# Local attention on one core: values as weights in two column tiles, and the mask added by products of the identity on TensorE

### What does this kernel compute?

```python
# SEQ = 1024 positions, CTX_LEN = 256, 8 query heads over 2 key heads, HEAD_DIM = 64
# BLOCK = 128, WINDOW = 128
def latent_window_attention(q, k, v, kc, vc, sink):
    nb = L // BLOCK
    kb, vb = band(k), band(v)          # each block with the block before and behind
    s_loc = einsum('bnqgrd,bnkgd->bngrqk', qb, kb) * scale
    s_ctx = einsum('bnqgrd,bcgd->bngrqc', qb, kc) * scale
    valid = (abs(i_pos - j_pos) <= WINDOW) & (j_pos >= 0) & (j_pos < L)
    s_loc = where(valid, s_loc, -inf)
    p = softmax(concatenate([s_loc, s_ctx, s_sink], axis=-1))   # the sink has no value
    o = einsum('bngrqk,bnkgd->bnqgrd', p_loc, vb) + einsum('bngrqc,bcgd->bnqgrd', p_ctx, vc)
    return o.reshape(B, L, N_Q_HEADS * dh)
```

### What does the change do?

Three things change in `window_attention`.

First, the mask. `side` and `eye` are copies of the window mask and of the identity in the type fp32r, made by ScalarE at the stage's start. After the score products of a bank TensorE adds the mask by a product of the identity with the mask's half, accumulated on the scores (L1085). The additions on VectorE are gone.

Second, the weighing. The values of a head, 64 columns, are now the stationary operand, and the transposed weights move, 128 columns. The two heads stand in the two column halves of the array (`tile_position`), so the outcome has channels along partitions: head m on 0 to 63, head m+4 on 64 to 127. The reciprocals are needed in the same form, so they are made before the weighing (`invert`) and spread over partitions by a product of `inv`, broadcast to 64 columns, with the identity (L1112). VectorE copies the spread reciprocals to SBUF (L1207) and multiplies (L1208) straight into `yT`. `turn_out` and `copy_out` are gone.

Third, `yT` now has its channels in another order (a partition tile holds heads m and m+4), so the rows of the branch matrix are loaded in that order: `load_branch` makes three DMAs of a tile where two were.

```diff
+        side, eye = s.sb("side", [P, 2, P], F32R), s.sb("eye", [P, P], F32R)
+        spread = s.sb("spread", [P, 2, P])
-        out = s.sb("out", [P, 2, H * HD])
...
                         mm = nc.tensor.matmul(pS[:, u % 2, col0:col0 + w], qT[r, m, n * P:(n + 1) * P], kT[r, k:k + w],
-                                              start=True, stop=True)
+                                              start=True, stop=(k == c0))
+                        for j1, lo, hi in ((0, 512, 640), (0, 256, 512), (1, 1024, 1280), (1, 896, 1024)):
+                            if col0 in (512, 896, 1024) and lo == col0 or (col0, lo) == (1024, 256):
+                                if u == 0:
+                                    pe.wait_ge(sides_set, 2)
+                                for i, t in enumerate(keys(n, j1)):
+                                    c = base(n, j1) + i * P
+                                    if abs(t - n) == 1 and lo <= c < hi:
+                                        mm = nc.tensor.matmul(pS[:, u % 2, c:c + P], eye[:], side[:, (t - n + 1) // 2],
+                                                              start=False, stop=True)
...
                     pe.wait_ge(copied_v, u + 1)
-                    if n:
-                        pe.wait_ge(y_copied, n)
+                    pe.wait_ge(inv_done, u + 1)
+                    if u >= 2:
+                        pe.wait_ge(o_done, u - 1)
                     for j in heads:
-                        tiles = keys(n, j)
-                        first = 0 if j == 0 else 10 - len(tiles)
-                        for k, t in enumerate(tiles):
-                            mm = nc.tensor.matmul(pO[:, u % 2, j * HD:(j + 1) * HD], probT[:, u % 2, first + k],
-                                                  v[:, t, j * HD:(j + 1) * HD], start=(k == 0), stop=(k == len(tiles) - 1))
+                        nc.tensor.matmul(pO[j * HD:(j + 1) * HD, u % 2, P:2 * P],
+                                         inv[:, u % 2, j:j + 1].to_broadcast([P, HD]), ident, start=True, stop=True,
+                                         tile_position=(0, j * HD))
+                    tiles = [keys(n, j) for j in heads]
+                    count = len(tiles[0])
+                    for k in range(count):
+                        for j in heads:
+                            mm = nc.tensor.matmul(pO[j * HD:(j + 1) * HD, u % 2, 0:P],
+                                                  v[:, tiles[j][k], j * HD:(j + 1) * HD],
+                                                  probT[:, u % 2, k if j == 0 else 10 - count + k], start=(k == 0),
+                                                  stop=(k == count - 1), tile_position=(0, j * HD))
                     mm.then_inc(pv_done, 1)
...
             def _(act):
                 act.wait_ge(ready, 1)
+                nc.scalar.activation(side[:], window[:], ACT.Copy).then_inc(sides_set, 1)
+                nc.scalar.activation(eye[:], ident, ACT.Copy).then_inc(sides_set, 1)
...
                     dve.wait_ge(s_full, u + 1)
                     for j in heads:
-                        tiles = keys(n, j)
...
-                            ins = nc.vector.tensor_tensor(own, own, window[:], ALU.add)
...
-                            ins = nc.vector.tensor_tensor(own, own, window[:, (way + 1) // 2], ALU.add)
-                    chain(ins)
-                    for j in heads:
                         N, c = P * len(keys(n, j)), base(n, j)
...
+                def invert(u):
+                    p = u % 2
+                    dve.wait_ge(rested, u + 1)
+                    if u >= 2:
+                        dve.wait_ge(pv_done, u - 1)
+                    chain(nc.vector.tensor_tensor(inv[:, p], total[:, u % 4], rest[:, u % 4], ALU.add))
+                    nc.vector.reciprocal(inv[:, p], inv[:, p]).then_inc(inv_done, 1)
...
                 def outputs(u):
...
                     dve.wait_ge(pv_done, u + 1)
+                    if u >= 2:
+                        dve.wait_ge(o_done, u - 1)
+                    chain(nc.vector.tensor_copy(spread[:, u % 2], pO[:, u % 2, P:2 * P]))
+                    nc.vector.tensor_tensor(yT[:, m, n * P:(n + 1) * P], pO[:, u % 2, 0:P], spread[:, u % 2], ALU.mult
+                                            ).then_inc(o_done, 1)
...
                 for u in range(len(STEPS)):
+                    invert(u)
                     copy(u)
                     if u:
                         outputs(u - 1)
-                    if u and u % 4 == 0:
-                        copy_out(u // 4 - 1)
...
+def load_branch(eng, w, mats, m, loaded):
+
+    by_heads = mats[0].rearrange("(j m i) c -> j i m c", j=2, i=HD)
+    for j in range(2):
+        eng.dma_start(w[64 * j:64 * j + 64, 0], by_heads[j][:, :, m * P:(m + 1) * P]).then_inc(loaded, 16)
+    eng.dma_start(w[:, 1], by_tiles(mats[1])[:, :, m * P:(m + 1) * P]).then_inc(loaded, 16)
```

More of the change, by code:

```diff
@@ L1034, in window_attention @@
     with Stage(nc, name) as s:
-        window = s.sb("window", [P, 2, P])
+        window, side, eye = s.sb("window", [P, 2, P]), s.sb("side", [P, 2, P], F32R), s.sb("eye", [P, P], F32R)
         sk, nsk = s.sb("sk", [P, H]), s.sb("nsk", [P, H])
@@ L1046, in window_attention @@
                                                        s.sem("copied_v"), s.sem("pv"))
-        side_done = s.sem("side")
-        o_done, turned_out, y_copied, chain_sem = s.sem("o"), s.sem("turned_out"), s.sem("y_copied"), s.sem("chain")
+        side_done, sides_set = s.sem("side"), s.sem("sides_set")
+        o_done, inv_done, chain_sem = s.sem("o"), s.sem("inv_done"), s.sem("chain")
         with nc.Block() as block:
@@ L1172, in maxima @@
                     for j in heads:
-                        tiles = keys(n, j)
-                        sides = [(tiles.index(t), t - n) for t in (n - 1, n + 1) if t in tiles and 0 <= t < NB]
-                        (k, way), c = sides[0], base(n, j)
-                        if len(sides) == 2:
-                            own = pS[:, p, c + k * P:c + k * P + 512].rearrange("p (a k) -> p a k", k=256)[:, :, 0:P]
-                            ins = nc.vector.tensor_tensor(own, own, window[:], ALU.add)
-                        else:
-                            own = pS[:, p, c + k * P:c + (k + 1) * P]
-                            ins = nc.vector.tensor_tensor(own, own, window[:, (way + 1) // 2], ALU.add)
-                    chain(ins)
-                    for j in heads:
                         N, c = P * len(keys(n, j)), base(n, j)
@@ L1195, in copy @@
                         "p (k t) -> p k t", t=P)).then_inc(copied_v, 1)
+                def invert(u):
[5 more added lines that the diff above has]
+                    nc.vector.reciprocal(inv[:, p], inv[:, p]).then_inc(inv_done, 1)
                 def outputs(u):
                     n, m = STEPS[u]
-                    p = u % 2
-                    dve.wait_ge(rested, u + 1)
-                    chain(nc.vector.tensor_tensor(inv[:, p], total[:, u % 4], rest[:, u % 4], ALU.add))
-                    chain(nc.vector.reciprocal(inv[:, p], inv[:, p]))
                     dve.wait_ge(pv_done, u + 1)
-                    nc.vector.tensor_tensor(
-                        out[:, n % 2].rearrange("p (j m i) -> p j m i", j=2, i=HD)[:, :, m],
-                        pO[:, p, 0:2 * HD].rearrange("p (j i) -> p j i", i=HD),
-                        inv[:, p].unsqueeze(2).to_broadcast([P, 2, HD]), ALU.mult).then_inc(o_done, 1)
-                def copy_out(n):
-                    dve.wait_ge(turned_out, n + 1)
-                    for b in range(2):
-                        ins = nc.vector.tensor_copy(yT[:, 2 * b:2 * b + 2, n * P:(n + 1) * P], pY[:, b])
-                    ins.then_inc(y_copied, 1)
+                    if u >= 2:
[3 more added lines that the diff above has]
+                                            ).then_inc(o_done, 1)
                 maxima(0)
@@ L1225, in _ @@
                 outputs(len(STEPS) - 1)
-                copy_out(NB - 1)
 def prepare_recurrence(nc, name, cst, ident, rkv, lora_a, lora_b, k_k, gate_g2, kk, lora_in, g_dram):
@@ L2109, in load @@
         sp.dma_start(self.room[:], by_tiles(self.dram)).then_inc(self.loaded, 16)
-        for j in range(2):
-            sp.dma_start(self.w[:, j], by_tiles(self.mats[j])[:, :, 0:P]).then_inc(self.loaded, 16)
+        load_branch(sp, self.w, self.mats, 0, self.loaded)
 def merge_branches(nc, name, ident, ya, yr, mats, gates_dram, out, x, xT, ahead, source):
@@ L2147, in weights @@
                         sp.wait_ge(ps_full, at["out", m - 2] + 1)
-                    for j in range(2):
-                        sp.dma_start(w[:, m % 2, j], by_tiles(mats[j])[:, :, m * P:(m + 1) * P]
-                                     ).then_inc(w_full[m % 2], 16)
+                    load_branch(sp, w[:, m % 2], mats, m, w_full[m % 2])
                 def gates(m):
@@ L2187, in _ @@
                         if i:
```

(6 more changed lines are left out.)

8 lines of the change are left out of this document (removed).

### What does the profiler show before the change?

The page is one execution under the profiler, slowest core; times in us unless marked ns, Lnnn a source line. Parts: engine busy times, 40 slices in busy tenths (PEclk is TensorE's granted clock), DMA queues, the critical chain, the costliest instruction groups (busy, mean ns, idle before and its releaser), DMA issues. The chain is left out here.

```text
span 4790.4 us, 90175 instructions
## 1 busy us (share of the span) xinstructions
PE 4342.4 (91%) x39650; PEld 3482.5 (73%) x39650; DVE 2104.8 (44%) x3024; ACT 1363.5 (28%) x2020; POOL 1158.9 (24%) x891
## 2 busy tenths in 40 slices
PE   6998996999998989999998889997999698998798
PEld 3877885899994467888876748873777484886676
DVE  2017544454444125324323135416667504443897
ACT  2114202222222011000012123314666312332675
POOL 2320122444442122333321112121122111311212
PEclk9999997999999999999999889997999888999999
DMA  7310110000006411111112100017999301002898
GB/s 282 101 49 7 45 27 27 4 4 4 4 4 254 140 49 40 48 48 48 48 63 82 35 19 5 10 49 290 305 304 293 101 22 39 5 19 79 314 371 303
DMA packets 320293, 471.97 MB, mean 99 GB/s; under 512 B 43409, under 2 KB 201066, under 8 KB 310738
## 3 DMA queue, kind: packets, MB, share of 16 engines
q1 hardware_dynamic: 299474, 391.22, 23.7%
q0 software_dynamic: 17024, 63.11, 4.7%
q10 hardware_dynamic: 3456, 12.58, 0.7%
HBM read 416.52 MB, written 50.33 MB: 97 GB/s over the span
## 5 line engine op out<-in xcount | busy, mean ns | idle before, releaser
L3978 DVE TENSOR_TENSOR l_experts_lo<-l_raw_room,l_experts_hi 128x1024 fp32r<-128x1024 f32 x256 | 299.7, 1220 | 48.8 <-ACT l_experts_hi L3911 48.4
L3911 ACT ACTIVATE l_experts_hi<-l_raw_room 128x1024 fp32r<-128x1024 f32 x256 | 255.3, 1058 | 62.6 <-DMA l_raw_room<-in_w_up_dram 39.1
L185 PE MATMUL mlp_ps<-h_hi,mlp_w_hi 128*128 128x512 f32 x512 | 202.1, 395 | 7.8 <-DVE h_lo L595 7.8
L1745 POOL TENSOR_TENSOR rec_lv<-rec_ab,rec_masks 128x512 f32<-128x512 f32 x120 | 145.0, 1226 | 247.5 <-DVE rec_ab L1662 160.6
L185 PE MATMUL mlp_ps<-h_lo,mlp_w_hi 128*128 128x512 f32 x512 | 201.1, 393 | 0.0
L185 PE MATMUL mlp_ps<-h_hi,mlp_w_lo 128*128 128x512 f32 x512 | 200.9, 392 | 0.0
L1681 DVE TENSOR_TENSOR rec_x<-rec_x,rec_all_ps 128x1024 f32<-128x1024 f32 (+1 forms) x100 | 111.4, 1114 | 193.3 <-PE rec_all_ps L1463 193.3
L2326 ACT ACTIVATE mlp_hid_hi<-mlp_pos 128x1024 f32 x32 | 34.0, 1062 | 570.3 <-DVE mlp_pos L2336 570.3
L160 POOL CAST mlp_w_hi<-mlp_w 128x1024 fp32r<-128x1024 f32 x64 | 66.4, 1038 | 498.6 <-issue 228.3
L185 PE MATMUL mlp_ps<-mlp_hid_hi,mlp_w_lo 128*128 128x512 f32 x448 | 174.5, 389 | 0.0
L185 PE MATMUL mlp_ps<-mlp_hid_lo,mlp_w_hi 128*128 128x512 f32 x448 | 174.5, 389 | 0.0
(11 more groups left out here) (746 smaller groups left out, 11691.2 us busy)
## 6 DMA issues: line engine op xcount, KB each, us to landing
l_raw_room<-in_w_gate_dram SPq DMA_DIRECT2D x128, 512.0 KB, 6.7
l_raw_room<-in_w_up_dram SPq DMA_DIRECT2D x128, 512.0 KB, 8.0
l_experts_raw_down<-in_w_down_dram SPq DMA_DIRECT2D x64, 1024.0 KB, 8.7
rec_out_w_ada<-in_w_ada_dram SPq DMA_DIRECT2D x24, 1024.0 KB, 12.1
mlp_w<-in_w_mlp_up_dram SPq DMA_DIRECT2D x32, 512.0 KB, 3.8
mlp_w<-in_w_mlp_down_dram SPq DMA_DIRECT2D x32, 512.0 KB, 3.4
l_choose_w_ada<-in_w_ada_dram POOLq DMA_DIRECT2D x16, 1024.0 KB, 16.2
l_in_w<-in_w_in_dram SPq DMA_DIRECT2D x18, 512.0 KB, 4.0
```

Source lines behind the costliest of these rows:

```text
L185: mm = self.nc.tensor.matmul(ps[0:rows, c, 0:n], w[b][:, k, 0:rows], x[:, k, t0:t0 + n], start=(k + j == 0), stop=(k == kt - 1 and j == 2))
L1745: nc.gpsimd.tensor_tensor(b["lv"][:, lv % 2], b["ab"][:, :, 0], masks[:, d, lv].unsqueeze(1).to_broadcast([P, 8, RCH]), ALU.mult).then_inc ...
L3911: nc.scalar.activation(hi[:, q % RING], piece(e, u), ACT.Copy).then_inc(hi_done, 1)
L3978: nc.vector.tensor_tensor(lo[:, q % RING], piece(e, u), hi[:, q % RING].bitcast(F32), ALU.subtract).then_inc(lo_done, 1)
```

### How long did it take before?

| | |
|---|---|
| median of 3 runs | 4792.77 us (4792.47 to 4793.12) |
| the profiled execution | 4792.26 us, span 4790.4 us |
| TensorE's granted clock, mean over the span | 0.947 |
| busy over the span | PE 91%, DVE 44%, ACT 28%, POOL 24% |
| stage `window_attention` | 366.08 to 539.34 us, 173.3 us |
| in that stage busy | PE 155.9 us, DVE 123.8 us, ACT 83.8 us |

### Faster or slower?

Change in run time: +0.22%.

The changed kernel takes 4801.75 us (median of 11 runs) where the kernel before takes 4791.31 (12 runs): a ratio of 1.0022 with a 95% interval of 1.0011 to 1.0032, so 5 to 15 us slower, with 10.4 us between the medians. A twelfth run of the changed kernel, slow at 11265.58 us, is left out. Forecast were 13.8 us and a slower kernel. In the profiled execution the span is 4803.4 us (before 4790.4), and TensorE's mean granted clock is 0.947 as before.

What follows compares the result with a forecast made beforehand. The prediction took a loop between VectorE's copy and TensorE's scores in the local attention as the bound. +15.1 - 2.6 + 1.3 = +13.8 us on 4792.26 gave 4806.1 us (4806.6 against the median), range 4789 to 4819.

Steps and rivals of the forecast that it cites:

- 24 three-tile intervals: Local attention steps with three local tiles: 24 at 5.88 us, 141.1 against 126.0, so +15.1 us.
- four two-tile intervals: Next four steps, with two local tiles: costs and savings came to 0.15 us, taken as 0.
- end, from the last regular copy to the next stage: Stage's end: two shorter weighings, no last transposes and copies, one more spread copy: -2.6 us.
- start, from first product to third copy: Stage's start: first mask product waits for ScalarE's copies, less the mask additions: +1.3 us, bounds 0 and +3.
- later stages: Merge: three weight DMAs a tile in place of two stay hidden: 0, or +2.7 us without that cover.
- The loop: Local attention's three-tile step, through VectorE's copy and TensorE's scores: 4.90 us before, 5.88 us predicted after the change.
- The switches: Scores of a three-tile step: three visits of mask products, with changes of array shape, cost 1.50 us together.
- four bunches: Sign in three-tile steps: score products in four groups, with mask products of first duration over 0.3 us between them.
- the first rival: Scores of a three-tile step: changes of shape cost nothing, loop 4.81 us, kernel 4779 us; chance 0.12.
- the second: Scores of a three-tile step: only emptying the array is paid, loads hidden; loop 5.36 us, kernel 4793 us; chance 0.13.
- the fourth: Scores: a mask product costs 0.23 us, four times a step, +17 us, kernel 4824 us; chance 0.05.
- The third rival: Local attention: TensorE's clock falls more often, ten falls adding 9 us, kernel 4816 us; chance 0.15.

### Why was the prediction right, and where it was off?

| step | predicted | measured in the trace |
|---|---|---|
| 24 three-tile intervals | +15.1 us | +15.1 (141.14 against 126.02) |
| four two-tile intervals | 0 | -1.6 (17.85 against 19.49) |
| end, from the last regular copy to the next stage | -2.6 | -3.0 (5.64 against 8.61) |
| start, from first product to third copy | +1.3 | +2.9 (22.81 against 19.91) |
| later stages | 0 | the merge, from its first product to the next stage's, 129.5 us for 129.5 |
| sum | +13.8 | +13.4 in the stage; medians +10.4 |

That the sum came out within 0.4 us is partly luck: the two-tile steps and the start were each 1.6 us off, one to either side. So is the +15.1 to the tenth. The undisturbed loop is 5.84 us for the 5.88 forecast, 0.9 us less over 24 steps, and one fall of the clock, which 24 × 5.88 left out, put 0.9 us back.

**The loop.** It was right that the loop through VectorE's copy and the scores sets the pace, and not TensorE's busy share: taking 0.8 us off the weighing gave nothing by itself where that loop held (4.90 us a step with column tiles, the mask on VectorE and the reciprocal behind the copy, as before), and moving a reciprocal of 0.27 us by one place gave 0.27 us in every step. Each run's distance is the same sum with a term exchanged: 4.38 without masks, 5.18 with VectorE's, 4.90 with the reciprocal behind, 5.84 with three visits.

**The switches.** The three visits were priced at 1.50 us; the difference of the changed kernel and the one without masks is 1.46. It can be read in the step above. From the single mask product to the next scores 0.26 us pass (440.37 to 440.63) and from the pair 0.37 (441.26 to 441.63), which is 0.05 us for the one product and 0.16 for two (0.11 more) with 0.21 on top of each. The scores between, 440.63 to 441.26, take 0.63 us for two pairs of 0.216: another 0.20. At the third visit, into transposes of the same shape, only 0.17 us pass. The score products stand in three groups, not in the four bunches that the prediction names as a sign. So the first rival (switches free) and the second (loads hidden, copies 5.3 us apart) fall, and so does the fourth, since a pair of mask products takes 0.11 us longer than one (0.44 and 0.33).

The weight loads (PEld) of the same step show what is not hidden:

```profile
440.37 0.19 PEld L1085 LDWEIGHTS window_pS<-window_side,window_eye 128*128 128x128 f32 x1
440.62 0.30 PEld L1076 LDWEIGHTS window_pS<-rkv 64*128 64x128 f32 x4
...
442.61 1.08 PEld L1099 LDWEIGHTS window_pS<-ident,window_prob 128*128 128x128 f32 x10
```

At a change of shape the load begins with its own first product (440.37 and 440.37, 440.62 and 440.63), so nothing hides it. Behind the mask product at 442.48 the transposes have the same shape, and their first load begins before their first product (442.61 and 442.65). The Trainium skill (TensorE: Matmul & The Clock Gate, The mechanism) says that a weight load overlaps products in flight only where the row group differs. The trace agrees at the changes between 64 and 128 rows, but not for the transposes, whose ten loads run beside products of the same 128 rows; so here it is the change of shape that decides.

**The two-tile steps** were mis-sized by 1.6 us. My sum started from the 19.49 us of before and took away and added single operations, and so kept what falls of the clock had cost there. These are the first and the last of the four intervals of the kernel before, both without a turned output (columns as in the earlier trace rows; the third from the end is TensorE's clock):

```profile
512.04:516.70 4.66, 4.66 (x42) 4.22 (x41) 3.24 (x11) 2.73 (x7) 0.00 (x0) 1.00 0.01 4
526.69:531.53 4.84, 4.08 (x21) 3.36 (x21) 3.24 (x11) 2.13 (x6) 0.00 (x0) 0.65 0.00 0
```

With the clock at 1.00 throughout, two-tile steps take 4.14 us in the run with the mask on VectorE and the reciprocal behind the copy; four of them and one turn of 1.25 are 17.8 us, 1.7 less than 19.49. Of this 0.7 is the fall in the last interval. The other 1.0 is the after-effect of the fall in the step ahead: TensorE is behind and busy without a pause, so that the scores start 1.35, 1.17 and 0.96 us after the first three copies (513.39 after 512.04 is the first), where they start 0.84 after every copy of the 24 intervals. In the changed kernel no fall comes near these steps, the clock stands at 1.00 and the loop is 4.46 us in each.

**The start** was mis-sized by 1.6 us. Of that 0.7 is ahead of the first reduction: it began 1.97 us later, not 1.3, because behind its masks TensorE still had half of the first step's scores to run, at a granted clock of 0.50 (from 373.43, eight instructions in 2.08 us, where the earlier trace rows has eight in 1.14). The other 1.0 us is in the first two intervals, 5.77 and 5.15 us for 5.09 and 4.82, which I had left as they were (bound +1.5); their cause was not looked for.

**The clock** did not fall more often: 0.99 and 1.00 in the two stretches, one fall in the early steps (6.34 and 6.24 us in place of 5.84). The third rival falls with it. The 24 intervals hold that one fall, worth 0.9 us, as those of before do (5.82 us in place of 4.90), so the measured +15.1 is one of like with like.

**The branch weights** stayed hidden: three loads a tile, and the stage of the merge took as long as before. The new loads cost SP more than I had put:

```profile
L2149 SPq DMA_DIRECT2D merge_w<-in_w_branch_rwkv_dram x7: 508/509/1340, 1556.8 to 1651.0; - x7
...
L2096 SPq DMA_DIRECT2D merge_w<-in_w_branch_attn_dram x14: 604/607/619, 1575.3 to 1670.6; - x14
L2097 SPq DMA_DIRECT2D merge_w<-in_w_branch_rwkv_dram x7: 592/606/612, 1576.6 to 1671.2; - x7
```

These are issues in ns (min, median, max) of the view by tile, the first row of the kernel before, the others of the changed one: 607 ns a half for 379 in the earlier trace rows, and the untouched load of the other matrix takes 606 for 509. The prediction's 0.38 us was the shorter of the two.

### What carries over to other kernels?

Price an operation that is moved to TensorE by the shape it forces on the array and not by its columns: here a product of 0.05 us cost 0.36 us on average, because it stood between products of another shape, and twice as many in the neighbours' shape cost under 0.1 us each. Count the visits first, then bring them together or cut the product to the neighbours' shape. And before anything is taken off a busy engine, find the loop that sets the pace: a small operation in that loop (the reciprocal ahead of the copy) weighs more than a large one beside it (the weighing).

### What did the runs show that was not expected?

- Eight mask products of 64 rows cost 0.61 us in one order and, by the copies 4.71 and 4.49 us apart, 0.22 us less in another with the same work. Here, in a shape with two halves, the order decided how much ran side by side.
- SP took 607 ns to issue a load of half a tile of the branch weights where it took 379 for the whole tile before, and the load of the other matrix, whose code is the same, took 606 for 509. In the run with the masks alone, which keeps the old loads, both took what they took before (378 and 508), so the rise goes with the new loads; why was not tried.
- In the run with the masks alone the copies stand 7.20, 5.57, 6.08 and 6.08 us apart although TensorE is busy nearly throughout. The copy behind a turned output is late, since the output's transposes and copies come first, and the next one follows the scores again. The block takes 24.9 us: four rows of 6.08, the four transposes of 0.46 (453.99 to 454.45), and some 0.15 in which TensorE waits for the late copy.
